# Layer norm's weight and offset applied by rows ahead of bf16 transposes, and the final product moved to GpSimd and ScalarE

## What was changed

The rows of `ln_g` and `ln_b` are loaded, spread over all partitions. VectorE makes (CO - mean) * weight, then times root plus offset, both in place and in float32; ScalarE takes silu of the row into bf16, into the same memory. TensorE transposes in bf16, a group into two banks instead of four, and ScalarE only copies out, twice 128x1024 instead of four times 128x512. The order on VectorE and ScalarE is new. The sample rows keep their path. In the output, GpSimd multiplies tiles 0 to 11 by `final_g`, and ScalarE then by the root, one tile later in its order; VectorE's `finish` goes.

```diff
 def ln_trans(q):                                     # TensorE
-        for c in range(4):
-            b = banks.take(pe, ('lt', q, c))
+        for hf in range(2):
+            b = banks.take(pe, ('lt', q, hf))
             for pq in range(4):
-                pe.wait_ge(s.at('cz', 4 * q + pq))
-                i = pe.e.transpose(out=m.PS[b][:, pq * 128:(pq + 1) * 128],
-                                   in_=m.CO[:, 4 * q + pq, c * 128:(c + 1) * 128], identity=m.ID32[:])
+                pe.wait_ge(s.at('lnz', 4 * q + pq))
+                for c in range(2):
+                    i = pe.e.transpose(out=m.PSH[b][:, c * 512 + pq * 128:c * 512 + (pq + 1) * 128],
+                                       in_=m.LNZ[:, 4 * q + pq, (2 * hf + c) * 128:(2 * hf + c + 1) * 128],
+                                       identity=m.IDB[:])
...
-    def normalise(p):                                # ScalarE
+    def silu(p):
+        act.e.activation(out=m.LNZ[:, p, 0:512], in_=m.CO[:, p, :], func=AF.Silu)._wait_ge(
+            *s.at('affine', p)).then_inc(*s.up('lnz', p))
     def lnot(q):
-        for c in range(4):
...
+        for hf in range(2):
+            name = ('lt', q, hf)
+            act.e.activation(out=m.LNOT[:, 2 * hf:2 * hf + 2, :], in_=r3(m.PSH[banks.of[name]], 2),
+                             func=AF.Copy)._wait_ge(*s.at('made', name)).then_inc(*s.up('lnot', (q, hf), bank=name))
+    def root_row(p):
+        act.wait_ge(s.at('rsf', p))
+        y, n = residual_of(m, p)
+        act.e.activation(out=y, in_=y, func=AF.Copy, scale=stat(m, p, 3, n))._wait_ge(*s.at('yg', p)).then_inc(
+            *s.up('fin', p))
...
-    for p in (4, 5, 6):                              # ScalarE, order of the last stage
-        normalise(p)
+    for p in range(4, 8):
+        silu(p)
     for p in range(NPH - 4):
+        if q < 2 and pq == 3:
+            silu(4 * (q + 2))
+            silu(4 * (q + 2) + 1)
         square_out(p, last)
         if q < 2:
             gate_conv(q + 2, pq)
+        if p > 0:
+            root_row(p - 1)
...
         if pq == 1:
             lnot(q + 1)
-        if pq == 0:
-            normalise(4 * (q + 1) + 3)
-        if q < 2 and pq >= 2:
-            normalise(4 * (q + 2) + pq - 2)
         if q < 2 and pq == 3:
-            normalise(4 * (q + 2) + 2)
+            silu(4 * (q + 2) + 2)
+            silu(4 * (q + 2) + 3)
...
+            elif hf == 0:                            # after the first square of tile 12
+                root_row(11)
...
+    def centre(p):                                   # VectorE
+        dve.wait_ge(s.at('lng'))
+        dve.e.scalar_tensor_tensor(out=m.CO[:, p, :], in0=m.CO[:, p, :], scalar=m.MV[:, p, 0:1], in1=m.LNG[:],
+                                   op0=ALU.subtract, op1=ALU.mult)._wait_ge(*s.at('mv', p // 4)).then_inc(
+            *s.up('centre', p))
+    def affine(p):
+        dve.wait_ge(s.at('lnb'))
+        dve.wait_ge(s.at('rln', p // 4))
+        dve.e.scalar_tensor_tensor(out=m.CO[:, p, :], in0=m.CO[:, p, :], scalar=m.RLN[:, p:p + 1], in1=m.LNB[:],
+                                   op0=ALU.mult, op1=ALU.add)._wait_ge(*s.at('centre', p)).then_inc(
+            *s.up('affine', p))
-    def finish(p):
...
     ln_stats(0)                                      # VectorE, order of the last stage
+    for p in range(4):
+        centre(p)
+    for p in range(4):
+        affine(p)
     ln_h()
     ln_stats(1)
+    for p in range(4, 8):
+        centre(p)
     pointwise(0)
+    for p in range(4, 8):
+        affine(p)
     for p in range(NPH - 4):
         residual(p, 0)
-        if last is not None:
-            finish(last)
         residual(p, 1)
...
-        if q < 2 and pq == 1:
-            ln_stats(q + 2)
+        if q < 2:
+            if pq < 2:
+                ln_stats(q + 2, (2 * pq, 2 * pq + 1))
+            else:
+                t = 4 * (q + 2) + 2 * pq - 4
+                centre(t)
+                centre(t + 1)
+                affine(t)
+                affine(t + 1)
...
     def root_out(p):                                 # GpSimd, after the power
+        y, n = residual_of(m, p)
+        pool.wait_ge(s.at('fgb'))
+        pool.e.tensor_tensor(out=y, in0=y, in1=m.FGB[0:n, :], op=ALU.mult).then_inc(*s.up('yg', p))
...
+    sp.e.dma_start(out=m.LNG[:], in_=m.rows_d[0:1, 512:1024].partition_broadcast(128)).then_inc(*s.landed('lng'))
+    sp.e.dma_start(out=m.LNB[:], in_=m.rows_d[0:1, 1024:1536].partition_broadcast(128)).then_inc(*s.landed('lnb'))
```

More of the change, by code:

```diff
@@ L139, in place @@
     m.ng_d = din("norm_g", (1, 1024))
-    m.rows_d = din("rows", (1, 512))
+    m.rows_d = din("rows", (1, 1536))
     m.wt_d = din("wtab", (NCHUNK, 128, 384))
@@ L167, in place @@
     m.DWB, z = at(z, "DWB", (128, 512), F32)
+    m.LNG, z = at(z, "LNG", (128, 512), F32)
     assert z <= z_win + 24 * 1024
@@ L185, in place @@
     m.CO, z = at(z_u, "CO", (128, NPH, 512), F32)
+    m.LNZ = m.CO.bitcast(BF16)[:]
     assert z <= o
@@ L268, in place @@
     assert z <= o
+    m.LNB, z = at(o, "LNB", (128, 512), F32)
     m.HTH, o = at(o, "HTH", (128, 8, 64), BF16)
     m.US, o = at(o, "US", (128, 4, 2, 32), F32)
+    assert z <= o
     m.VS32, o = at(o, "VS32", (128, 4, 2, 48), F32)
@@ L406, in ln_trans @@
     def ln_trans(q):
-        for c in range(4):
-            b = banks.take(pe, ('lt', q, c))
+        for hf in range(2):
+            b = banks.take(pe, ('lt', q, hf))
             for pq in range(4):
-                pe.wait_ge(s.at('cz', 4 * q + pq))
-                i = pe.e.transpose(out=m.PS[b][:, pq * 128:(pq + 1) * 128],
-                                   in_=m.CO[:, 4 * q + pq, c * 128:(c + 1) * 128], identity=m.ID32[:])
-            i.then_inc(*s.up('made', ('lt', q, c)))
+                pe.wait_ge(s.at('lnz', 4 * q + pq))
[3 more added lines that the diff above has]
+                                       identity=m.IDB[:])
+            i.then_inc(*s.up('made', ('lt', q, hf)))
     def ln_h():
@@ L437, in pointwise @@
             for c in range(4):
-                pe.wait_ge(s.at('lnot', (q, c)))
+                pe.wait_ge(s.at('lnot', (q, c if q == 'h' else c // 2)))
                 i = pe.e.matmul(m.PS[b][:, 0:n], lhsT=m.PWW[:, c, mm * 128:(mm + 1) * 128], rhs=src[:, c, 0:n],
@@ L638, in gate_conv @@
             *s.at('made', name)).then_inc(*s.up('sgc', (q, c), bank=name))
-    def normalise(p):
-        act.wait_ge(s.at('rln', p // 4))
-        act.e.activation(out=m.CO[:, p, :], in_=m.CO[:, p, :], func=AF.Identity, scale=m.RLN[:, p:p + 1],
-                         bias=m.NMR[:, p:p + 1])._wait_ge(*s.at('nmr', p // 4)).then_inc(*s.up('cz', p))
+    def silu(p):
+        act.e.activation(out=m.LNZ[:, p, 0:512], in_=m.CO[:, p, :], func=AF.Silu)._wait_ge(
+            *s.at('affine', p)).then_inc(*s.up('lnz', p))
     def lnot(q):
-        for c in range(4):
[L647 to L650, removed]
+        for hf in range(2):
+            name = ('lt', q, hf)
+            act.e.activation(out=m.LNOT[:, 2 * hf:2 * hf + 2, :], in_=r3(m.PSH[banks.of[name]], 2),
+                             func=AF.Copy)._wait_ge(*s.at('made', name)).then_inc(*s.up('lnot', (q, hf), bank=name))
     def square_out(p, last):
@@ L754, in scalar_program @@
     gate_conv(1, 3)
-    for p in (4, 5, 6):
-        normalise(p)
+    for p in range(4, 8):
+        silu(p)
     last = None
@@ L925, in root, with ln_stats @@
                             scalar2=None, op0=ALU.add)._wait_ge(*s.at('mv', key)).then_inc(*s.up('var', key))
+        if key != 'h':
+            return
         dve.e.scalar_tensor_tensor(out=nm, in0=m.MV[0:n, i:i + w, 0:1].rearrange("p a b -> p (a b)"), scalar=-1.0, in1=rs,
                                    op0=ALU.mult, op1=ALU.mult)._wait_ge(*s.at('rln', key)).then_inc(*s.up('nmr', key))
-    def ln_stats(q):
+    def ln_stats(q, js=(0, 1, 2, 3)):
         dve.wait_ge(s.at('co', (7, 1)))
-        for p in range(4 * q, 4 * q + 4):
+        for p in (4 * q + j for j in js):
             dve.e.bn_stats(out=m.BNS[:, p, :], in_=m.CO[:, p, :]).then_inc(*s.up('bns', p))
-        for p in range(4 * q, 4 * q + 4):
+        for p in (4 * q + j for j in js):
             i = dve.e.bn_aggr(out=m.MV[:, p, :], in_=m.BNS[:, p, :])._wait_ge(*s.at('bns', p))
-        i.then_inc(*s.up('mv', q))
-        root(4 * q, 4, 128, q)
+        if js[-1] == 3:
+            i.then_inc(*s.up('mv', q))
+            root(4 * q, 4, 128, q)
+    def centre(p):
[9 more added lines that the diff above has]
+            *s.up('affine', p))
     def ln_h():
@@ L1084, in vector_program @@
     ln_stats(0)
+    for p in range(4):
+        centre(p)
+    for p in range(4):
+        affine(p)
     ln_h()
     ln_stats(1)
+    for p in range(4, 8):
+        centre(p)
     pointwise(0)
-    last = None
+    for p in range(4, 8):
+        affine(p)
     for p in range(NPH - 4):
@@ L1091, in vector_program @@
         residual(p, 0)
-        if last is not None:
-            finish(last)
```

(8 more changed lines are left out.)

## The computation

```python
def mixer_layer(x, pool_hist, conv_hist, p0, ...):
    h = rms_norm(x, norm_g)
    u, g_pool, v_a, v_b, g_conv = jnp.split(h @ w_in, ...)      # 1024 -> 5 x 512
    pooled = multiscale_pool(concat(pool_hist, u), p0, T)        # then a 128x128 mix per group, a scale
    pool_out = jax.nn.silu(g_pool) * pooled
    c = causal_dwconv(concat(conv_hist, v_a * sigmoid(v_b)), dw_w, dw_b)   # 31 taps, 512 channels
    c = jax.nn.silu(layer_norm(c, ln_g, ln_b))                   # over the 512 channels of a frame
    c = c @ pw_w + pw_b                                          # 512 -> 512
    conv_out = jax.nn.silu(g_conv) * c
    y = x + concat(pool_out, conv_out) @ w_out                   # 1024 -> 1024
    return y, ...
# after the layer: y_prompt = rms_norm(y, final_g)
```

## Where the time went without the edit

| | before |
|---|---|
| median of 3 runs | 276.61 us |
| the profiled execution: its own time | 276.81 us |
| its span on the slowest core | 275.8 us (273.4 to 275.8 over the cores) |
| TensorE busy | 252.8 us, 92% |
| VectorE busy | 176.2 us, 64% |
| ScalarE busy | 152.8 us, 55% |
| GpSimd busy | 63.0 us, 23% |

### Profiler output for the unedited kernel

One profiled execution on the slowest core, in us unless ns is written; L12 is line 12 of the kernel. 1 busy time (PEld: TensorE's weight loads), 2 busy tenths in 40 slices (PEclk: granted clock), 3 DMA queues, 4 the chain that ended last, 5 costly groups with the idle time before them and its releaser, 6 DMA issues.

```text
span 275.8 us, 4992 instructions; the slowest of 8 cores (273.4 to 275.8 us)
## 1 busy us (share of the span) xinstructions
PE 252.8 (92%) x1818; PEld 139.6 (51%) x1818; DVE 176.2 (64%) x291; ACT 152.8 (55%) x270; POOL 63.0 (23%) x106
## 2 busy tenths in 40 slices
PE   4278998799999999999999989999999999999991
PEld 1177447746644464444566544544644554564440
DVE  1443146347389999999885554455666657457983
ACT  0544348889832099752299935834724560563374
POOL 0417542275600000005100002101211120137231
PEclk9999999999999999999999999999999999999997
DMA  6999999600389964545699009241333642455345
GB/s 125 321 320 339 324 308 325 183 0 2 90 134 142 243 122 115 93 99 106 154 176 191 2 1 286 96 152 45 120 142 113 268 155 77 154 228 179 127 171 228
DMA packets 23337, 44.52 MB, mean 161 GB/s; under 512 B 9681, under 2 KB 13649, under 8 KB 23186
## 3 DMA queue, kind: packets, MB, share of 16 engines
q1 hardware_dynamic: 21538, 39.03, 45.3%
q0 software_dynamic: 1488, 4.85, 10.8%
q10 hardware_dynamic: 288, 0.33, 0.3%
HBM read 38.13 MB, written 10.93 MB: 178 GB/s over the span
## 4 chain that ended last, share of the span: by engine, by line
PE 76%; DMA 8%; SPq 4%; ACT 3%; issue 3%; DVE 2%; POOL 2%; ACTq 0%
PE PS L345 39%; PE PS L454 20%; DMA XA<-xp 8%; PE PS L439 5%; PE PS L399 4%; SPq L1236 4%; PE PS L411 3%; DVE HG L813 2%; ACT HG L592 2%; PE PS L336 2%; PE PS L354 1%; PE PS L386 1%; POOL STAT L1128 1%; SPq L1233 1%; PE PS L467 1%
## 5 line engine op out<-in xcount | busy, mean ns | idle before, releaser
L345 PE MATMUL PS<-HT,WIN 128*128 128x512 bf16 x576 | 130.3, 379 | 1.2 <-ACT U L606 0.9
L345 PEld LDWEIGHTS PS<-HT,WIN 128*128 128x128 bf16 x576 | 55.5, 98 | 64.5 <-issue 1.5
L621 ACT ACTIVATE WT<-WTAB,PP 128x384 bf16<-128x384 f32 x64 | 33.9, 606 | 4.5 <-DMA WTAB<-wtab 4.5
L656 ACT ACTIVATE JUNKB<-XR 128x1024 bf16<-128x1024 f32 x12 | 12.7, 1059 | 42.7 <-DVE XR L961 42.7
L961 DVE TENSOR_TENSOR XR<-PS,XR 128x512 f32<-128x512 f32 x32 | 22.0, 689 | 18.8 <-PE PS L454 18.7
L454 PE MATMUL PS<-WOUT,PL 128*128 128x512 bf16 x128 | 32.8, 379 | 0.0
L454 PE MATMUL PS<-WOUT,MIXC 128*128 128x512 bf16 x128 | 32.8, 379 | 0.0
L813 DVE SCALAR_TENSOR_TENSOR HG<-XA,STAT,GB 128x1024 bf16<-128x1024 f32 x16 | 20.6, 1286 | 17.7 <-POOL STAT L1128 17.6
L601 ACT ACTIVATE HT<-PS 128x1024 bf16<-128x1024 bf16 x16 | 16.4, 1025 | 12.4 <-PE PS L336 12.4
L1128 POOL TENSOR_TENSOR STAT<-STAT,NEGH 128x1 f32<-128x1 f32 (+1 forms) x33 | 19.9, 603 | 2.7
L454 PEld LDWEIGHTS PS<-WOUT,MIXC 128*128 128x128 bf16 x128 | 12.5, 98 | 15.1
(11 more groups left out here) (123 smaller groups left out, 315.5 us busy)
## 6 DMA issues: line engine op xcount, KB each, us to landing
XA<-xp SPq DMA_DIRECT2D x16, 512.0 KB, 16.5
XR<-xp SPq DMA_DIRECT2D x16, 512.0 KB, 3.5
STG<-w_in SPq DMA_DIRECT2D x12, 512.0 KB, 17.7
yp<-XR SPq DMA_DIRECT2D x12, 512.0 KB, 2.8
vdram<-VST SPq DMA_DIRECT2D x4, 520.0 KB, 4.7
VS<-vdram SPq DMA_DIRECT2D x4, 520.0 KB, 6.8
WIN<-w_in POOLq DMA_DIRECT2D x2, 1024.0 KB, 19.3
WOUT<-w_out POOLq DMA_DIRECT2D x1, 2048.0 KB, 17.7
```

The lines of the kernel that those rows point to most:

```text
L345: i = pe.e.matmul(m.PS[b][:], lhsT=weights(blk, k), rhs=m.HT[:, q, k, :], start=k == 0, stop=k == 7)
L621: act.e.activation(out=m.WT[ch % 4][:, :, j * 16:(j + 1) * 16], in_=m.WTAB[i][:], func=AF.Copy, scale=m.PP[:, 13 + j:14 + j]).then_inc(*s. ...
L656: act.e.activation(out=m.JUNKB[0:n, :], in_=y, func=AF.Square, scale=1.0 / 32.0, accum_out=stat(m, p, 2, n))._wait_ge(*s.at('res', (p, 1)) ...
```

## Timing with the edit

Run time went down by 1.1%.

| | before | after |
|---|---|---|
| time, median of 4 runs | 276.30 us | 273.29 us (272.81 to 274.43) |
| ratio, 95% interval | | 0.989 (0.9845 to 0.9935) |
| the profiled execution: its own time | 276.81 us | 273.35 us |
| its span on the slowest core | 275.8 us | 272.3 us (270.0 to 272.3 over the cores) |
| TensorE busy | 252.8 us | 249.3 us |

About 3.0 us faster. The cores reach the last stage at different moments in either kernel (first transposes between 172.8 and 175.7 us), so the useful measure is one stretch of the chain of waits: from the first of the last stage's transposes to the start of ScalarE's last scaling. It is 96.70 us on each of the eight cores before, and 93.75 to 93.78 us after.

The account below looks back on a forecast made before the run. The prediction took TensorE, back to back from 164.9 us to its last product at 270 us, as the bound. Its sum was 276.6 - 1.9 (transposes, less waits) + 0.2 = 274.9 us, range 273.2 to 277.0.

Parts of the forecast that it names:

- TensorE sets the end, so its time is the kernel's time: TensorE alone, 164.9 to 270 us: a microsecond less work there is a microsecond less span, unless a new wait appears.
- A group becomes 0.75 us shorter: Last stage's 64 transposes, four groups of 16: each from 1.75 us to about 1.0 in bf16, 3.0 us in all.
- The first group's gain is lost and 0.2 us more, because VectorE's eight new passes make ScalarE late: First group: eight VectorE passes, about 0.65 us each, delay ScalarE's second copy to 179.7 us; pointwise product, begun 178.7, waits.
- The fourth group waits 0.2 us: Fourth group of the last stage's transposes: it may wait 0.2 us, though groups after the first have slack.
- GpSimd's product takes 2.3 to 2.8 us and costs 0 to 0.5 us at the end: Output: GpSimd's two-input product estimated from a 1.16 us cast; ScalarE catches up before tile 15, 0 to 0.5 us lost.
- Strongest way to the other side: GpSimd takes 3.5 us or more a tile and the kernel gets slower: ScalarE waits for tile 11 until about 265 us, 2.4 us late at the last square; time about 277.2 us; slower 0.14.

## Review

### Why the prediction was right, and where its terms were not

The change was forecast faster, 276.6 to 274.9 us with a range from 273.2; it went from 276.3 to 273.3, which is near the fast edge of that range. The direction and the mechanism were right, the gain was put too low. The main cause is the one forecast: in the last stage of the kernel before, TensorE works back to back up to its last product, and the change takes work from it. A group of 16 transposes takes 0.89 us in bf16 (1.00 in the second group) instead of 1.75 (1.90) in float32: four groups, 0.86 + 0.90 + 0.86 + 0.86 = 3.48 us less. With all of the change but the bf16 transposes, the kernel took 276.46 us beside 276.74 before; with the norm and its transposes changed and the final product left on VectorE, 273.37 us, and the last stage was 3.41 us shorter.

- *TensorE sets the end, so its time is the kernel's time.* Right. From the first of these transposes to ScalarE's last scaling every core took 96.70 us before and 93.76 us after (the median core): 2.94 us, nearly all of the gain of 3.0.
- *A group becomes 0.75 us shorter.* Too small, 0.86 to 0.90 measured. The price was the convolution's bf16 product of the same shape, 0.0625 us each, from its busy time; the bf16 transposes ran at 0.89 / 16 = 0.056 us. The convolution's products run at that rate too where they stand in the chain of waits: 24 of them in 1.34 us, 0.056 each. So the price was there before the change, in another view than the one it was taken from.
- *The first group's gain is lost and 0.2 us more, because VectorE's eight new passes make ScalarE late.* This step failed, and it is most of the missing gain: 0.95 us was taken off, and nothing was lost. VectorE's passes came as forecast (5.31 us for eight, 0.66 each, where 0.65 was put). ScalarE was not as late as forecast. The second copy out of PSUM was put at 179.7 us in the trace of before. It ended at 177.56 on a core that runs 0.83 us earlier, 1.3 us sooner than forecast, and the pointwise product went through without a wait. Part of this is that short neighbours overlap: three gates of 0.57 us took 1.52 us, two copies of 1.00 us took 1.90 us. Whole durations added up from ScalarE's pass on the sample rows (173.55 us) on, with 1.03 for a copy, put the second copy's end 0.5 us too late. For the other 0.8 us, and for its start of the pointwise product at 178.7 us (179.14 less the 0.75 saved is 178.4), the forecast gives no working, so that part stays open.
- *The fourth group waits 0.2 us.* It waited 0.10: its pointwise product took 3.55 us instead of 3.45.
- *GpSimd's product takes 2.3 to 2.8 us and costs 0 to 0.5 us at the end.* Both in range: 2.36 us, and from the first of the transposes to the last scaling the whole change took 93.76 us beside 93.29 with the product left on VectorE, 0.47 us for the wait in the fourth group and the end. But the way at the end was another. The forecast looked to ScalarE, which does wait 1.42 us for GpSimd's product of tile 11 but has its next input from VectorE no sooner. The chain runs through VectorE: its pass over the sample rows' output took 1.97 us instead of 0.41, and its first product with `final_g` 2.66 instead of 0.69, each while GpSimd was multiplying: 3.53 us lost. After that VectorE needs 1.32 us a half tile where TensorE gives one in 1.73, so it catches up in part, and is still 0.42 us late at the last one.
- *Strongest way to the other side: GpSimd takes 3.5 us or more a tile and the kernel gets slower.* It did not come; the twelve products took 2.35 to 2.38 us.

The move of the final product brought nothing: alone it took 276.93 us beside 276.74, with the last stage 0.23 us longer, because ScalarE's new scaling stands ahead of the normalising of tile 15 and TensorE waits for that row.

With float32 transposes the same move cost at most 0.04 us, though VectorE was held up there too. The traces show the difference: TensorE comes to the last output products 0.7 us later against GpSimd's products, so VectorE's passes meet these later in their course and lose 2.28 us instead of 3.53. At about 0.4 us a half tile VectorE makes up for 2.28 us before the last tile, and not for 3.53 before the end. That moment was not varied by itself.

### What to carry to other kernels

Where one engine works back to back to the end, price a change by what it takes from that engine, and take the price from instructions that run back to back. Before a wait on another engine is put into the sum, step through its passes by the starts in a timeline, since neighbouring short passes overlap. Work taken off an engine that does not set the end bought nothing here, and the engine that it was moved to held up the one that it was taken from: look in the trace at which passes get longer while the other engine works.

### What the runs showed of the hardware

Two of VectorE's passes with both operands in SBUF were held up while GpSimd multiplied two SBUF operands. The timeline after, at tiles 10 and 11:

```profile
251.94 2.36 POOL L1181 TENSOR_TENSOR XR<-XR,FGB 128x1024 f32<-128x1024 f32 x1
...
252.62 1.97 DVE L1011 TENSOR_TENSOR XST<-XST,RSH 128x256 f32<-128x256 f32 x1
...
255.44 2.35 POOL L1181 TENSOR_TENSOR XR<-XR,FGB 128x1024 f32<-128x1024 f32 x1
...
255.68 2.66 DVE L1153 TENSOR_TENSOR XF<-XR,FGB 128x512 f32<-128x512 f32 x1
```

GpSimd ends at 254.30 and 257.79 us, VectorE at 254.59 and 258.34: each pass begins under GpSimd's and ends 0.3 to 0.55 us behind it. Without GpSimd's products they took 0.41 and 0.69 us. VectorE's residual pass, one operand in PSUM, was never stretched: 0.678 to 0.693 us in all 32, some of them under GpSimd's products (one at 187.85 us, inside the product from 187.67 to 190.05). The other way round, a GpSimd pass over one column took 1.46 us instead of 0.22 and ended 0.08 us after two VectorE passes with both operands in SBUF, in the timeline after:

```profile
207.53 1.41 DVE L967 SCALAR_TENSOR_TENSOR CO<-CO,RLN,LNB 128x512 f32<-128x512 f32 x2
207.56 1.46 POOL L1176 TENSOR_SCALAR STAT<-STAT 128x1 f32<-128x1 f32 x1 [6.29 <-ACT JUNKB L660]
```

The Trainium skill says so on its page "SBUF — State Buffer", section "Who interferes with whom": a VectorE instruction with two SBUF inputs and a GpSimd instruction that reads SBUF exclude each other for the whole instruction, and the one that is issued second is the one that waits. The numbers above agree that one waits for the other. On the order they agree but for one point: the second of the two VectorE passes in the last timeline starts at 208.20 us, after GpSimd's, and still goes ahead of it.

A transpose of 128x128 in float32 cost TensorE 1.75 / 16 = 0.109 us and in bf16 0.056, at a granted clock of 1.00 (before) and 0.99 (after) of the 2.4 GHz level over 175 to 270 us: a factor of two, though the single records differ little (272 and 219 ns), because neighbours overlap.
